# Key and query norms of the latent heads: root on ScalarE and reciprocal on VectorE in place of GpSimd's power; tile 1's queries ahead of its keys; a later wait for the LRU output

**Trace summary.** The page is one execution under the profiler, slowest core; times in us unless marked ns, Lnnn a source line. Parts: engine busy times, 40 slices in busy tenths (PEclk is TensorE's granted clock), DMA queues, the critical chain, the costliest instruction groups (busy, mean ns, idle before and its releaser), DMA issues.

```text
span 2061.1 us, 29345 instructions
## 1 busy us (share of the span) xinstructions
PE 1924.8 (93%) x9946; PEld 1493.8 (72%) x9946; DVE 1328.4 (64%) x2591; ACT 1086.5 (53%) x2014; POOL 370.4 (18%) x326
## 2 busy tenths in 40 slices
PE   7999989999999999999489999899999999999991
PEld 4689658888787777776347896588887877777770
DVE  2566668888555766666355566688885658666664
ACT  3435358788211666666333444587881126666660
POOL 1000250000001233333120003400000012333330
PEclk9999989999999999999789999899999999999996
DMA  6023201213125999998640232021122269999978
GB/s 258 31 92 127 62 0 32 62 32 113 62 102 200 378 347 361 368 368 306 262 171 31 96 123 62 1 49 45 32 113 81 104 254 361 356 368 368 365 253 325
DMA packets 118608, 366.87 MB, mean 178 GB/s; under 512 B 19178, under 2 KB 27988, under 8 KB 118484
## 3 DMA queue, kind: packets, MB, share of 16 engines
q1 hardware_dynamic: 98900, 327.50, 44.7%
q0 software_dynamic: 18432, 33.60, 4.3%
q10 hardware_dynamic: 1152, 4.19, 0.5%
HBM read 323.28 MB, written 75.50 MB: 193 GB/s over the span
## 4 chain that ended last, share of the span: by engine, by line
PE 83%; DVE 7%; issue 3%; DMA 2%; ACT 2%; POOL 2%; PEldq 0%; ACTq 0%; SPq 0%; another core or an unknown queue 0%; POOLq 0%; DVEq 0%
PE PS L2184 16%; PE PS L1864 12%; PE PS L2205 10%; PE PS L2138 9%; PE PS L2030 7%; PE PS L2004 7%; PE PS L1832 5%; PE PS L2017 4%; PE PS L2169 3%; DVE mem L1433 1%; DMA mem<-in_exp_w 1%; PE PS L1948 1%; PE PS L1810 1%; PE PS L2084 1%; PE PS L1824 1%
## 5 line engine op out<-in xcount | busy, mean ns | idle before, releaser
L1697 DVE TENSOR_TENSOR w_up_low<-mem,w_up_high 128x2048 fp32r<-128x2048 f32 x128 | 287.6, 2289 | 195.5 <-ACT w_up_high L1062 195.4
L981 ACT ACTIVATE mem<-mem 128x1024 f32<-128x1024 f32 (+7 forms) x288 | 221.1, 770 | 85.4 <-DVE mem L1433 85.3
L1433 DVE CUSTOM_DVE_ANT_0 mem<-PS,mem 128x1024 f32<-128x1024 f32 (+7 forms) x288 | 210.6, 755 | 71.6 <-PE PS L2004 57.4
L1062 ACT ACTIVATE w_up_high<-mem 128x2048 fp32r<-128x2048 f32 x128 | 237.5, 1906 | 27.1 <-DMA mem<-in_exp_w 27.0
L2205 PE MATMUL PS<-mem 128*128 128x512 f32 x512 | 232.0, 596 | 2.5 <-ACT mem L1081 2.5
L2030 PEld LDWEIGHTS PS<-mem 128*128 128x128 f32 x1728 | 216.8, 192 | 21.8 <-issue 10.6
L671 POOL TENSOR_SCALAR mem<-mem 128x1 f32<-128x1 f32 (+3 forms) x90 | 22.2, 246 | 1145.1 <-ACT mem L926 401.6
L2184 PE MATMUL PS<-w_up_high,rows_high 128*128 128x512 f32 x512 | 223.0, 436 | 0.6 <-DVE rows_low L1705 0.5
L2030 PE MATMUL PS<-mem 128*128 128x64 f32 x1728 | 215.4, 270 | 0.0
L2184 PE MATMUL PS<-w_up_high,rows_low 128*128 128x512 f32 x512 | 200.2, 391 | 0.0
L2184 PE MATMUL PS<-w_up_low,rows_high 128*128 128x512 f32 x512 | 199.4, 389 | 0.0
(11 more groups left out here) (283 smaller groups left out, 3654.5 us busy)
## 6 DMA issues: line engine op xcount, KB each, us to landing
mem<-in_exp_w SPq DMA_DIRECT2D x192, 1024.0 KB, 15.3
mem<-y_rows SPq DMA_DIRECT2D x32, 512.0 KB, 7.8
mem<-in_w_in SPq DMA_DIRECT2D x6, 1536.0 KB, 7.0
k_stack<-qk_parts SPq DMA_DIRECT2D x36, 256.0 KB, 4.3
q_stack<-qk_parts SPq DMA_DIRECT2D x36, 256.0 KB, 6.4
out<-mem SPq DMA_DIRECT2D x2, 4096.0 KB, 15.0
mem<-in_w_out SPq DMA_DIRECT2D x16, 512.0 KB, 8.0
mem<-out SPq DMA_DIRECT2D x16, 512.0 KB, 4.3
```

Of the source, the lines that this page charges most:

```text
L981: A(v, v, ACT.Exp, bias=mxs[:, k:k + 1], scale=-1.0, accum_out=sums[:, k:k + 1]).then_inc(a_exp, 1)
L1062: A(w_up_hi[b % 2][c].bitcast(F32R), w_up[b % 4][c], ACT.Copy).then_inc(m_wh, 1)
L1433: V.tensor_tensor_reduce(Pm[u % NPM][m][:, 0:nk], PS[:, (s % 2) * 1024:(s % 2) * 1024 + nk], (mask if kind else dist)[:, SEQ - nk:SEQ], -1 ...
L1697: V.tensor_tensor(w_up_lo[b % 4][c].bitcast(F32R), w_up[b % 4][c], w_up_hi[b % 2][c], ALU.subtract).then_inc(m_wl, 1)
```

**Timings so far.**

- median of 3 runs: 2063.24 us (2063.14 to 2063.71)
- the profiled execution: 2063.05 us
- its span: 2061.1 us
- PE / PE weight load busy: 93% / 72%
- DVE / ACT / POOL busy: 64% / 53% / 18%
- chain that ended last: PE 83%, DVE 7%, issue 3%, DMA 2%, ACT 2%, POOL 2%
- mean granted TensorE clock: 0.969 of full speed

**Reference program.**

```python
def rms_norm(x, g):
    xf = x.astype(jnp.float32)
    y = xf * lax.rsqrt(jnp.mean(xf * xf, axis=-1, keepdims=True) + EPS)
    return (y * g.astype(jnp.float32)).astype(x.dtype)
...
def mla_mixer(c_q, c_kv, k_rope, cq_g, ckv_g, w_uq, w_ukv, q_g, k_g, out_g, cos, sin):
    B, S, _ = c_q.shape
    q = (rms_norm(c_q, cq_g) @ w_uq).reshape(B, S, MLA_HEADS, MLA_QK_DIM)            # 6 heads x 96
    kv = (rms_norm(c_kv, ckv_g) @ w_ukv).reshape(B, S, MLA_HEADS, MLA_NOPE_DIM + MLA_V_DIM)
    k_nope, v = kv[..., :MLA_NOPE_DIM], kv[..., MLA_NOPE_DIM:]
    k_r = jnp.broadcast_to(k_rope[:, :, None, :], (B, S, MLA_HEADS, MLA_ROPE_DIM))
    k = jnp.concatenate([k_nope, k_r], axis=-1)
    q = rms_norm(q, q_g)
    k = rms_norm(k, k_g)
    q = jnp.concatenate([q[..., :MLA_NOPE_DIM], apply_rotary(q[..., MLA_NOPE_DIM:], cos, sin)], axis=-1)
    k = jnp.concatenate([k[..., :MLA_NOPE_DIM], apply_rotary(k[..., MLA_NOPE_DIM:], cos, sin)], axis=-1)
```

**Modification.** Three things change, in both layers.

- The key norms (`root_k`) and query norms (`root_q`) of the latent heads are formed by a Sqrt on ScalarE, in its instruction stream after the squares of the same tile, and a reciprocal on VectorE. GpSimd keeps the norms of the latents and then goes on to the LRU products.
- VectorE rotates the shared key part (`rotate_k`) after the first tile's key sums and not before them, and PE computes the queries of tile 1 ahead of its keys and values.
- VectorE's wait for the LRU products moves from before the first bias pass to the first `o_out`.

```diff
-    order += [("qu", 0), ("qu", 1), ("kv", 0), ("kv", 1)]
-    order += [(kind, 2 * i + c) for i in range(1, T) for kind in ("kv", "qu") for c in range(2)]
+    order += [(kind, c) for kind in ("qu", "kv") for c in range(2)]
+    order += [(kind, 2 + c) for kind in ("qu", "kv") for c in range(2)]
+    order += [(kind, 2 * i + c) for i in range(2, T) for kind in ("kv", "qu") for c in range(2)]
...
-                for q in range(2 * T, 4 * T):
-                    if q < 3 * T:
-                        n = 2
-                        pool.wait_ge(a_sq, q + 1)
-                    else:
-                        n = MH
-                        pool.wait_ge(dv_ss, q - T + 1)
-                    if q < 3 * T + 2:
-                        pool.wait_ge(dv_qn, q - 1)
-                    else:
-                        pool.wait_ge(dv_kn, 3 * (q - 2 - 3 * T) + 3)
-                    rstd(rs[q % 2][:, 0:n], ss[q % 2][:, 0:n], n, pl_qk)
-                    if q >= 3 * T:
-                        pool.wait_ge(dv_qs, q - 3 * T + 1)
-                        rstd(qrs, qss, MH, pl_q)
+                for i in range(T):
+                    q = 2 * T + i
+                    pool.wait_ge(a_sq, q + 1)
+                    pool.wait_ge(dv_qn, q - 1)
+                    rstd(rs[q % 2][:, 0:2], ss[q % 2][:, 0:2], 2, pl_qk)
                 pool.wait_ge(l_dv, L_INV)
...
+                def root_k(i):
+
+                    q = 3 * T + i
+                    act.wait_ge(dv_ss, 2 * T + i + 1)
+                    if i < 2:
+                        act.wait_ge(dv_qn, q - 1)
+                    else:
+                        act.wait_ge(dv_kn, 3 * (i - 2) + 3)
+                    A(rs[q % 2][:, 0:MH], ss[q % 2][:, 0:MH], ACT.Sqrt, bias=c_eps).then_inc(a_qr, 1)
+
+                def root_q(i):
+
+                    act.wait_ge(dv_qs, i + 1)
+                    if i >= 1:
+                        act.wait_ge(dv_qu, 2 * i)
+                    A(qrs, qss, ACT.Sqrt, bias=c_eps).then_inc(a_rq, 1)
...
                     ins.then_inc(a_sq, 1)
+                    root_k(i)
                     if i >= 1:
                         heads_out(i - 1, 0)
                         act.wait_ge(dv_qs, i)
...
                     ins.then_inc(a_q, 1)
+                    root_q(i)
                     if i >= 1:
                         heads_out(i - 1, 1)
...
-                kx = qn[0][:, 0:512].rearrange("p (t a b) -> p t a b", t=T, a=2)
-                link(V.tensor_tensor(kx, spread(kr, 2, [P, T, 2, MR]), tabk, ALU.mult))
-                V.tensor_tensor(kr[:, :, 0:16], kx[:, :, 0, 0:16], kx[:, :, 0, 16:32], ALU.subtract)
-                link(V.tensor_tensor(kr[:, :, 16:32], kx[:, :, 1, 0:16], kx[:, :, 1, 16:32], ALU.add))
-
+                def rotate_k():
+
+                    kx = qn[0][:, 0:512].rearrange("p (t a b) -> p t a b", t=T, a=2)
+                    link(V.tensor_tensor(kx, spread(kr, 2, [P, T, 2, MR]), tabk, ALU.mult))
+                    V.tensor_tensor(kr[:, :, 0:16], kx[:, :, 0, 0:16], kx[:, :, 0, 16:32], ALU.subtract)
+                    link(V.tensor_tensor(kr[:, :, 16:32], kx[:, :, 1, 0:16], kx[:, :, 1, 16:32], ALU.add))
 
                 def queries(i):
 
-                    dve.wait_ge(pl_q, i + 1)
+                    dve.wait_ge(a_rq, i + 1)
+                    link(V.reciprocal(qrs, qrs))
...
                     if i >= 1:
                         queries(i - 1)
-                    dve.wait_ge(pl_qk, T + i + 1)
+                    else:
+                        rotate_k()
+                    dve.wait_ge(a_qr, 2 * T + i + 1)
+                    link(V.reciprocal(rs[q % 2][:, 0:MH], rs[q % 2][:, 0:MH]))
...
                 def o_out(h):
 
                     p, kind = h // 2, h % 2
+                    if h == 0:
+                        dve.wait_ge(pl_yl, 4)
...
-                dve.wait_ge(pl_yl, 4)
                 dve.wait_ge(s_bias, 32)
...
                 pe.wait_ge(dv_cT, T)
+                latent_queries(1)
                 for i in range(1, T):
                     for c in range(2):
                         keys_values(i, c)
                     turn_heads(i - 1, 0)
-                    latent_queries(i)
+                    if i >= 2:
+                        latent_queries(i)
                     turn_heads(i - 1, 1)
```

More of the change, by code:

```diff
@@ L455, in build @@
         dv_pass, a_exp, dv_comb, a_pt = (sem(n) for n in ("biased", "exped", "combined", "p_out"))
-        a_q, dv_qs, pl_q, dv_qu, dv_qr = (
-            sem(n) for n in ("q_squared", "q_sums", "q_rstd", "q_normed", "q_rotated"))
+        a_q, dv_qs, a_rq, dv_qu, dv_qr = (
+            sem(n) for n in ("q_squared", "q_sums", "q_root", "q_normed", "q_rotated"))
         dv_o, a_o, dv_os, pl_o, dv_on, pe_y, dv_yT = (
@@ L1399, in _ @@
                     dve.wait_ge(a_sq, q + 1)
-                    dve.wait_ge(pl_qk, T + i - 1)
+                    if i < 2:
+                        dve.wait_ge(pl_qk, T + i - 1)
+                    else:
+                        dve.wait_ge(a_qr, 2 * T + i - 1)
                     link(V.tensor_reduce(ss[q % 2][:, 0:MH], sq[q % 2].rearrange("p (h d) -> p h d", d=MN), AX.X,
```

**Outcome.** The edit hardly moved the run time (+0.31%).

The changed kernel takes 2070.25 us (median of 7 runs, 2067.45 to 2077.17); the kernel before takes 2063.56 us beside it (7 runs, 2063.14 to 2064.34). The ratio is 1.0031, 95% interval 1.0021 to 1.0041: slower by about 0.3%, where 0.3% faster was forecast. The profiled execution of the changed kernel is its fastest, 2067.45 us.

A forecast was written before the change was run, and what follows sets the result against it. The prediction took three successive stages in each layer as the bound: transition, eight-tile loop, start of attention. Its terms, 7.5 - 7.2 - 2 - 1.3, gave -3 us a layer, -6 in two: 2057 us, range 2047 to 2069.

The forecast's parts named there:

- transition: Stage before the loop, to the latent heads: shorter root and queries pulled ahead gain about 1.3 us a layer.
- loop: Loop over eight tiles: the round grows from 5.43 to about 6.75 us, about 7.5 us more a layer.
- end of the loop: From VectorE's last sum to the first bias pass: 12.4 us become 5.2 us, 7.2 us saved a layer.
- clock behind it: Attention scores after the first bias pass: without the long wait before them, about 2 us back a layer.
- A rival on that side: GpSimd holds VectorE's transition work for 10 us, loop grows 1.7 us a round: about 2072 us; slower had chance 0.22.
- this ring: Loop round: VectorE's work with two reciprocals, then ScalarE's root, copies and next squares, in all about 6.75 us.

**Why the prediction was wrong.**

The prediction was a sum of four terms a layer: transition -1.3 us, loop +7.5 us, end of the loop -7.2 us, clock behind it -2 us; in two layers -6 us, 2057 us. Measured were 2070.25 us against 2063.56 us, outside of the range of 2047 to 2069 us and to the other side. A rival on that side had been named with 2072 us, close to what was measured, but its mechanism did not occur: it had GpSimd hold VectorE at the transition for 10 us and each round grow by 1.7 us. The transition came out between 1.08 us shorter and 0.09 us longer, and the round grew by 1.25 us. That its number came close is luck.

**The main cause of the slower kernel is the query root's place in ScalarE's order.** The root waits for VectorE's last sum of a round, and what stands behind it on ScalarE, the copies out of the transposed heads and the next tile's copies and squares, waits with it; VectorE's first sum of the next round waits for those squares. VectorE works 4.51 us of the round and idles 2.17 us while ScalarE does that work, which makes the round 6.68 us long, where PE's ring had been 5.43 us. With the root of tiles 0 to 6 moved behind the next squares and nothing else changed, the round fell to 5.65 us from round 3 on and the kernel from 2070.38 to 2059.93 us, which is 0.2% faster than the kernel before (2064.01 us on the same chip).

**Right: the loop term.** +7.5 us a layer was forecast from a round of 6.75 us; the round came out at 6.68 us and rounds 1 to 7 took 7.3 and 8.1 us more. The forecast had this ring, written down instruction by instruction from durations of the trace before.

**Wrong: the end of the loop, the term of the sum with the largest error.** From the last sum to the first bias pass 12.4 us were to become 5.2 us; the trace after has 8.0 us in layer 0 (289.50 to 297.49 us) and 6.3 us in layer 1, so 4.4 and 6.1 us were saved and not 7.2. The forecast followed the query rotation from VectorE straight to its transposes. In PE's order three idle matmuls, which feed no output, stand between, 3.79 us long in layer 0 at the lower clock and 2.10 us in layer 1; they had been hidden by a wait of 4.12 us for the same queries, and became a cost when that wait went. In layer 0 the transposes started 2.9 us after the queries were ready. With the idle matmuls left out the kernel took 2066.96 us, 3.4 us less. Even then the stretch took 6.5 and 6.1 us in its trace and not 5.2: the transposes behind the wait took 1.49 us (0.82 us behind the idle matmuls) and the first scores 2.04 us (1.15 us), so part of the gain went back to the lower clock, which the forecast had not counted here.

**Wrong: the clock.** The 2 us a layer behind the first bias pass were to come from full clock once the long idle time was gone. The windows of the changed kernel say otherwise (columns: from and to, length, busy time of PE, PE weight load, DVE, ACT, POOL, granted clock, DMA share, GB/s):

```profile
258.00:285.00 27.00, 22.34 (x99) 12.25 (x97) 17.34 (x52) 15.70 (x50) 0.00 (x0) 1.00 0.00 1
285.00:308.00 23.00, 16.99 (x66) 10.36 (x64) 14.74 (x41) 12.82 (x29) 0.00 (x0) 0.85 0.00 0
1254.00:1282.00 28.00, 22.78 (x85) 12.69 (x83) 19.10 (x52) 12.08 (x43) 11.67 (x6) 0.88 0.52 114
1282.00:1308.00 26.00, 21.34 (x96) 12.05 (x96) 17.02 (x52) 15.07 (x47) 0.00 (x0) 1.00 0.00 1
1308.00:1332.00 24.00, 18.53 (x76) 11.73 (x76) 15.59 (x45) 14.55 (x35) 0.00 (x0) 0.86 0.00 0
```

The mean granted clock at the start of attention is 0.85 and 0.86 of full speed (2.4 GHz, the lower level is 1.2 GHz), against 0.75 in the kernel before, in the 27 us that begin in its seventh round (279 to 306 us, 1301 to 1328 us). In a second trace of the changed kernel it was 0.79 and 0.80. It is better, but the fall comes where the chain needs PE: behind the bias pass the four scores took 2.96 us in layer 0 and again 3.78 us, as before, in layer 1, and 3.78 us in both layers of the second trace. The stretch was 1.41 us shorter in layer 0 and 0.28 us longer in layer 1.

**Half right: the transition.** The gain of 1.3 us up to round 1 came out as 1.08 us in layer 0 and was gone in layer 1 (0.09 us longer); in the second trace it was 0.3 and 0.4 us. PE's wait did shrink, from 4.54 to 1.16 us, with the queries of tile 1 in it. But in layer 1 the four key products behind the wait ran at the lower clock and took 2.93 us, against 1.56 us in layer 0. And with these queries already done, PE met a new wait one round later, 3.36 us in layer 0 and 2.58 us in layer 1, behind which transposes or key products ran at the lower clock. GpSimd's LRU work, now in this place, also stretched VectorE's instructions there. The Trainium skill, SBUF — State Buffer, section Who interferes with whom, says that a VectorE instruction with two SBUF inputs contends with a GpSimd instruction that reads SBUF, and that one with at most one SBUF input, outside the two-port modes, does not. The traces agree with both, though not each such product was held: products of two SBUF operands took 1.84 and 2.28 us instead of 0.56 and 0.26 us beside GpSimd's products, but beside its scalings some took their usual 0.24 and 0.28 us; and the bias pass, with one operand in PSUM, took its usual 1.23 us beside the scalings when only the wait for them had been moved.

**What the parts are worth.** With only the wait for the LRU output moved, in the kernel before, the time fell from 2064.01 to 2060.14 us. So that part alone gave a gain (2.3 us a layer in the trace), and the rest of the change, the norms on ScalarE with the new order of tile 1, took it back and more; these two were not run apart. Even with the query root in its better place the whole change took 2059.93 us, the same within the scatter as the moved wait alone. The forecast of -3 us a layer was the small rest of a loss of 7.5 us and gains of 10.5 us, and an error of 3.8 us in the gains at the end of the loop and behind it (9.2 us forecast, 5.4 us measured in both layers) turned the sign.

**What stays open.** The two profiled executions of the changed kernel lay 0.7 and 1.9 us longer outside of the stage from the last projection matmul to the first value product of attention. In the first series its times scattered more (2067.45 to 2077.17 us, where the kernel before stayed within 1.2 us); beside the experiments the kernel before spread over 6.0 us itself. That low clock periods fall in different places from execution to execution is seen in the two traces, but how much of the scatter it makes was only argued. The root in its better place together with the idle matmuls left out was not run.

**What to carry to other kernels.**

When an operation moves to another engine, its place in that engine's order matters more than its length: a root of 0.30 us that waits for the end of a round delays all that stands behind it. Here putting it behind the next round's squares gave 1.03 us a round at full clock and 10.5 us in all. Before a long wait is counted as gained, look at what the waiting engine does in it: fillers that were free become the next wait. And a forecast that is the small rest of large terms deserves a chance near one half on each side.

**What the runs showed of the hardware.**

- Beside GpSimd's 4.65 us of products over 128x1024 floats, a VectorE instruction on 128x6 elements took 0.80 us instead of 0.23 us, and a copy of 128x3 elements 0.69 us (0.15 us in the kernel before). Beside its scalings, a product of 128x128 took 1.09 us, and the next one 0.28 us. So being small did not protect these instructions. The first two are of the kinds that the Trainium skill, SBUF — State Buffer, section Who interferes with whom, names as able to take the shared port pair (tensor_scalar and copy).
- It works both ways: GpSimd's two scalings took 5.76 us while VectorE waited or worked from PSUM, and 6.19 us beside VectorE's small SBUF instructions.
- Shorter waits of PE did not bring the full clock by themselves. In layer 1 of the changed kernel, in the 14 us up to its key products of tile 1, PE waited for another engine at most 1.16 us, just before them, instead of 4.54 us, and still they ran at a granted clock of 0.50, 2.93 us for four. In layer 0 the same four took 1.56 us and the fall came behind the next wait, of 3.36 us (transposes 1.51 us instead of 0.86 us). Between the loop's end, where the waits were 1.82 us instead of 4.12 us, and the first value product the granted clock still fell in both layers and in both traces, and with the idle matmuls left out the last transposes ran at 1.49 us instead of 0.82 us.
